# Attention by key group instead of by head pair: which four heads share one unit of work

## The chip, the cores and the metric

The kernel runs on one core of a Trainium2 chip. The time is device microseconds of one execution. A core has TensorE (PE in the profile, with its weight loads as PEld), VectorE (DVE), ScalarE (ACT), GpSimd (POOL) and SyncE (SP, which here issues most of the weight transfers). They run side by side and wait for each other by semaphores.

## The reference

Two blocks of the first kind and one of the second kind run over one sequence of 512 tokens with 1024 features. The first kind has a gated feed-forward layer, a mixing layer of three branches (sliding-window attention, a recurrence, a short convolution), and another feed-forward layer. The second kind has dilated attention in three groups, a gated delta rule and two merges. The change touches both attentions:

```python
# mixing layer, twice: 8 query heads in 2 key groups of 4, head size 64, blocks of 128 tokens
scores = einsum('bnqhgd,bnkhd->bnhgqk', qb, kb) * HEAD_DIM ** -0.5   # keys: this block and the one before
scores = where(mask, scores, -inf)
probs = softmax(concatenate([scores, sink], -1), -1)[..., :-1]
out = einsum('bnhgqk,bnkhd->bnqhgd', probs, vb)

# second kind of block, three groups with dilation 1, 4, 16, 8 heads each, a key and a value for each head
scores = einsum('brnqhd,brnkhd->brnhqk', qb, kb) * dh ** -0.5
p = exp(where(valid, scores, -inf) - m); den = sum(p)
o = einsum('brnhqk,brnkhd->brnqhd', p / den, vb)
# the three groups are then averaged with weights from m and den
```

## The kernel before, in words

Activations lie with features on the 128 partitions and the 512 tokens along the free axis. A head has 64 features, so a tile of 128 partitions holds two heads: `half(0)` is partitions 0 to 63, `half(1)` partitions 64 to 127. In the mixing layer `proj[:, j]`, j from 0 to 3, holds query head j of key group 0 in its lower half and query head j of key group 1 in its upper half; `proj[:, 4]` holds the two keys in the same way. In the dilated attention `ds_q[a][:, j]` and `ds_kv[a % 2][:, j]` hold queries and keys of eight heads in four tiles.

The attention is cut into units of one block of 128 queries and four heads: 8 units for each of the two mixing layers, 24 for the dilated attention (8 for each dilation `a`). Unit `u` has block `n = u // 2`. The rest, `u % 2`, is called `pair` in the code before: the unit takes tiles `2 * pair` and `2 * pair + 1`, both halves of each. A unit passes through these stages, each one step behind the one before:

- scores (`att_scores_pe`, L1065; `dsa_scores_pe`, L1261): TensorE contracts over the 64 features of one half and writes four heads' scores to banks 2 and 3. The loop runs over the two tiles and, inside, over the two halves `g`, so consecutive matmuls alternate between the lower and the upper half of the partitions. A unit has keys of 256 tokens (below: wide) or of 128 (narrow). In a mixing layer the two units of block 0 are narrow and six are wide; in the dilated attention six units of dilation 1 are wide, and the other 18 are narrow.
- mask, maximum (VectorE, `masked` L2529 and `dsa_masked_dve` L1325), exponentials (ScalarE, `exps` L2391 and `dsa_exps_act` L1354), in the mixing layer the division (VectorE, `divided` L2550).
- turn (`att_turn_pe`, `dsa_turn_pe`): TensorE transposes the four heads' probabilities; ScalarE copies them to `att_p` or `ds_p`.
- values (`att_pv_pe`, L1086; `dsa_pv_pe`, L1282): TensorE multiplies by 64 columns of values, so each product fills one half of the output partitions of bank 6. Again consecutive matmuls alternate between the halves. Before it the engine waits for `att_out`, the copy of the unit before out of bank 6.
- out (ScalarE, `out` L2408 and `dsa_out_act` L1370): 128 partitions by 256 columns of bank 6 are copied over the queries, which are no longer needed.

These stages are guests of the projections. A projection piece (`narrow_pe`, L1169) has two tiles of 24 matmuls each (L1183, L1184, L1185); after each tile the guests of one slot run (`att_guests_pe`, `dsa_guests_pe`): values of unit `slot - 10`, turn of unit `slot - 9`, scores of unit `slot - 7` in the mixing layer; values of `slot - 2`, turn of `slot - 1`, scores of `slot` in the dilated attention. All engines work through a fixed order written out by hand. In the mixing layer the projection has 20 slots (0 to 19), with attention guests in slots 7 to 17. In slots 15 to 18 the recurrence's own small products (L1135, L1140, L1156, L1161, L1166) follow. In even slots VectorE also splits the next weight piece into a high and a low part (L892), after ScalarE has made the high part (L885).

All matmuls of the attention are in fp32, and the trace records each as two passes; the projections are recorded as one. A transpose has one pass.

Of the kernel before, what the change touches and what calls it, by code (L numbers as in the profile page):

```python
# [127 lines left out]
def program(nc, w, out):  # L128
# [23 lines left out]
    with ExitStack() as ctx:  # L152
# [451 lines left out]
        def _(pool):  # L604
            def select(out_, pattern, base, cm, op, fill=0.0):
                pool.affine_select(out_, out_, pattern, op, fill, base=base, channel_multiplier=cm).then_inc(mask_step, 1)
                nstep[0] += 1
                pool.wait_ge(mask_step, nstep[0])
# [96 lines left out]
            def second_pool(pool):  # L705
# [18 lines left out]
                sm = sel_mix[:].rearrange("p j (h i) -> p j h i", h=2)  # L724
                for pair in range(2):
                    select(sm[:, 2 * pair:2 * pair + 2], [[-1, 2], [-2, 2], [0, HD]], -4 * pair, 1, ALU.not_equal, 1.0)
                pool.memset(pool_mark[:], 0.0).then_inc(dsa_masks, 1)
# [337 lines left out]
        def att_scores_pe(pe, l, u):  # L1065
            n, pair, U = u // 2, u % 2, 8 * l + u
            if U:
                pe.wait_ge(att_masked, U)
            wide = P if n == 0 else 2 * P
            for j in range(2):  # L1070
                for g in range(2):
                    last = pe.matmul(ps[:, 2 + g, j * 256:j * 256 + wide], proj[half(g), 2 * pair + j, n * P:(n + 1) * P],
                                     proj[half(g), 4, (n + 1) * P - wide:(n + 1) * P], start=True, stop=True)
            last.then_inc(att_scored, 1)
# [11 lines left out]
        def att_pv_pe(pe, l, u):  # L1086
            n, U = u // 2, 8 * l + u
            nk = 1 if n == 0 else 2
            if u == 0:
                pe.wait_ge(att_v_ready, l + 1)  # L1090
            pe.wait_ge(att_p_ready, U + 1)
            if U:
                pe.wait_ge(att_out, U)
            for kt in range(nk):
                for g in range(2):
                    last = pe.matmul(ps[half(g), 6, 0:256], att_v[:, n + 1 - nk + kt, half(g)], att_p[:, kt, 256 * g:256 * g + 256],
                                     start=(kt == 0), stop=(kt == nk - 1))
            last.then_inc(att_pv, 1)
# [162 lines left out]
        def dsa_scores_pe(pe, a, u):  # L1261
            n, pair, U = u // 2, u % 2, A0 + 8 * a + u
            if u == 0:
                pe.wait_ge(dsa_roped, 8 * a + 8)
            pe.wait_ge(att_masked, U)
            wide = dsa_wide(a, n)
            for j in range(2):
                for g in range(2):
                    last = pe.matmul(ps[:, 2 + g, j * 256:j * 256 + wide], ds_q[a][half(g), 2 * pair + j, n * P:(n + 1) * P],
                                     ds_kv[a % 2][half(g), 2 * pair + j, (n + 1) * P - wide:(n + 1) * P], start=True, stop=True)  # L1270
            last.then_inc(att_scored, 1)
# [10 lines left out]
        def dsa_pv_pe(pe, a, u):  # L1282
            n, pair, U = u // 2, u % 2, A0 + 8 * a + u
            nk = dsa_wide(a, n) // P
            if u == 0:
                pe.wait_ge(dsa_turn_read, 12 * (a + 1))
            pe.wait_ge(att_p_ready, U + 1)
            pe.wait_ge(att_out, U)
            for j in range(2):
                for kt in range(nk):  # L1290
                    for g in range(2):
                        last = pe.matmul(ps[half(g), 6, j * P:(j + 1) * P], ds_v[a % 2][:, 2 * pair + j, n + 1 - nk + kt, half(g)],
                                         ds_p[:, kt, (2 * g + j) * P:(2 * g + j + 1) * P], start=(kt == 0), stop=(kt == nk - 1))
            last.then_inc(att_pv, 1)
# [75 lines left out]
        def dsa_out_act(act, a, u):  # L1370
            n, pair, U = u // 2, u % 2, A0 + 8 * a + u
# [1012 lines left out]
        def mix_act(act, l):  # L2384
# [6 lines left out]
            def exps(u):  # L2391
                U, pair = 8 * l + u, u % 2
                wide = P if u < 2 else 2 * P
                act.wait_ge(att_max, U + 1)
                for i in range(4):
                    g, j = i // 2, 2 * pair + i % 2
                    act.activation(att_s[:, pair, i, 0:wide], att_s[:, pair, i, 0:wide], ACT.Exp, bias=att_nm[:, pair, i:i + 1],
                                   scale=att_rq[:, u // 2, j, g:g + 1], accum_out=att_den[:, pair, i:i + 1])
                act.activation(att_es[:, pair], att_dd[:, pair], ACT.Exp).then_inc(att_exp, 1)

# [7 lines left out]
            def out(u):  # L2408
                n, pair, U = u // 2, u % 2, 8 * l + u
                act.wait_ge(att_pv, U + 1)  # L2410
                act.activation(proj[:, 2 * pair:2 * pair + 2, n * P:(n + 1) * P], ps[:, 6, 0:256].rearrange("p (j t) -> p j t", j=2),
                               ACT.Copy).then_inc(att_out, 1)
# [105 lines left out]
        def mix_dve(dve, own, l):  # L2518
# [10 lines left out]
            def masked(u):  # L2529

                U, pair = 8 * l + u, u % 2
# [4 lines left out]
                s = att_s[:, pair, :, 0:wide]  # L2536
# [4 lines left out]
                by_group = lambda ap: ap.rearrange("p (g j) -> p g j", g=2)  # L2541
                mx = by_group(att_mx[:, pair])
                own(dve.tensor_reduce(att_mx[:, pair], s, AX.X, ALU.max))
                own(dve.tensor_tensor(mx, mx, att_rq[:, u // 2, 2 * pair:2 * pair + 2].rearrange("p j g -> p g j"), ALU.mult))
                sk = by_group(sinks[:, l])[:, :, 2 * pair:2 * pair + 2]
                own(dve.tensor_tensor(mx, mx, sk, ALU.max))
                own(dve.tensor_scalar(att_nm[:, pair], att_mx[:, pair], -1.0, None, ALU.mult))
                dve.tensor_tensor(by_group(att_dd[:, pair]), sk, by_group(att_nm[:, pair]), ALU.add).then_inc(att_max, 1)

# [300 lines left out]
```

## Time and profile before

| what | us |
|---|---|
| median of 3 runs | 3034.04 |
| lowest and highest | 3029.93, 3038.98 |
| the profiled execution | 3029.93 |
| its span in the profile | 3028.2 |
| TensorE busy | 2837.9 (94%) |
| VectorE busy | 1608.2 (53%) |
| ScalarE busy | 969.5 (32%) |
| GpSimd busy | 196.3 (6%) |

In a row of the profile, "64*128" behind a matmul is the part of the array that it uses: contracted partitions by output partitions. A start is given in us from the span's start. The modelled time of one matmul reaches into the next one, so the step from start to start tells the pace, not the duration. "Idle before" is the time that the engine waited, with the instruction that ended it.

### The profile page before, as it was taken

The page shows a single profiled execution, that of the slowest core. Times are in us where ns is not written, and L with a number is a line of the kernel's source. Part 1 is how long each engine was busy: PE and PEld are TensorE (multiplying, and loading weights), DVE is VectorE, ACT ScalarE, POOL GpSimd, SP SyncE. Part 2 cuts the span into 40 slices and gives each one's busy share as a digit, 9 for nine tenths or more (in the row PEclk, how much of TensorE's full clock was granted, in tenths as well). Part 3 has the DMA queues.
Part 4 walks back from the last instruction along what each step waited for, and adds up shares of the span by engine and source line. Part 5 has one row for each costly group of instructions (what it writes and reads, how often), then busy time and mean ns, then how long its engine had stood idle before and what let it go on. Part 6 is the DMA issues. An engine that isn't in the chain of part 4 may idle for free.

```text
span 3028.2 us, 43175 instructions
## 1 busy us (share of the span) xinstructions
PE 2837.9 (94%) x17788; PEld 2287.4 (76%) x17788; DVE 1608.2 (53%) x2074; ACT 969.5 (32%) x1461; POOL 196.3 (6%) x271
## 2 busy tenths in 40 slices
PE   6999999988999998999989888999989999968996
PEld 4888877676788887888876776888867777658775
DVE  6666565864767524333347744333355557655533
ACT  2222224522322223222335323222324445323322
POOL 2000000240000000000001400000010000023000
PEclk7999999999999999999999889999999999969998
DMA  6556452202446322232222012232222222100231
GB/s 243 199 192 208 155 171 70 73 3 84 163 163 227 134 77 84 86 116 93 84 81 74 16 43 70 84 110 95 86 90 77 77 70 70 53 1 4 73 104 42
DMA packets 45369, 298.64 MB, mean 99 GB/s; under 512 B 5664, under 2 KB 5792, under 8 KB 16800
## 3 DMA queue, kind: packets, MB, share of 16 engines
q1 hardware_dynamic: 36000, 229.31, 22.2%
q0 software_dynamic: 9216, 67.11, 6.5%
q8 instruction: 118, 1.93, 0.3%
q14 instruction: 35, 0.29, 0.0%
HBM read 294.30 MB, written 2.10 MB: 98 GB/s over the span
## 4 chain that ended last, share of the span: by engine, by line
PE 85%; DVE 11%; ACT 2%; issue 1%; DMA 0%; POOL 0%; SPq 0%; DVEq 0%; ACTq 0%; POOLq 0%
PE ps L915 17%; PE ps L916 17%; PE ps L917 17%; PE ps L1183 5%; PE ps L1185 5%; PE ps L1184 5%; PE ps L822 2%; PE ps L1490 1%; PE ps L1492 1%; PE ps L1491 1%; PE ps L785 1%; PE ps L2020 1%; PE ps L2004 1%; PE ps L2017 1%; DVE w_lo L892 1%
## 5 line engine op out<-in xcount | busy, mean ns | idle before, releaser
L915 PE MATMUL ps<-hn_hi,w_hi 128*128 128x512 f32 x1536 | 606.5, 395 | 33.6 <-DVE hn_lo L866 23.1
L916 PE MATMUL ps<-hn_lo,w_hi 128*128 128x512 f32 x1536 | 602.1, 392 | 0.0
L917 PE MATMUL ps<-hn_hi,w_lo 128*128 128x512 f32 x1536 | 601.6, 392 | 0.0
L892 DVE TENSOR_TENSOR w_lo<-w_raw,w_hi 128x2048 fp32r<-128x2048 f32 (+3 forms) x229 | 472.5, 2063 | 159.1 <-ACT w_hi L885 158.9
L885 ACT ACTIVATE w_hi<-w_raw 128x2048 fp32r<-128x2048 f32 (+3 forms) x229 | 394.4, 1722 | 115.2 <-PE ps L1185 98.5
L915 PEld LDWEIGHTS ps<-hn_hi,w_hi 128*128 128x128 f32 x1536 | 291.5, 190 | 99.5 <-issue 38.9
L1183 PE MATMUL ps<-hn_hi,w_hi 128*128 128x512 f32 x776 | 325.8, 420 | 20.5 <-DVE hn_lo L866 13.0
L916 PEld LDWEIGHTS ps<-hn_lo,w_hi 128*128 128x128 f32 x1536 | 291.5, 190 | 62.2 <-issue 1.8
L917 PEld LDWEIGHTS ps<-hn_hi,w_lo 128*128 128x128 f32 x1536 | 291.1, 190 | 61.1
L1184 PE MATMUL ps<-hn_lo,w_hi 128*128 128x512 f32 x776 | 306.8, 395 | 0.0
L1185 PE MATMUL ps<-hn_hi,w_lo 128*128 128x512 f32 x776 | 306.6, 395 | 0.0
L915 PE MATMUL ps<-act_hi,w_hi 128*128 128x512 f32 x704 | 287.2, 408 | 0.0
L916 PE MATMUL ps<-act_lo,w_hi 128*128 128x512 f32 x704 | 276.6, 393 | 0.0
L917 PE MATMUL ps<-act_hi,w_lo 128*128 128x512 f32 x704 | 276.6, 393 | 0.0
L986 ACT ACTIVATE silu<-ps 128x512 f32<-128x512 f32 x88 | 52.7, 599 | 596.9 <-PE ps L917 596.9
L1031 DVE TENSOR_TENSOR act_f<-silu,ps 128x512 f32<-128x512 f32 x88 | 60.5, 688 | 311.7 <-ACT silu L986 311.7
L813 DVE SCALAR_TENSOR_TENSOR ada_acc<-ada_w,cvec,ada_acc 128x256 f32 (+1 forms) x448 | 217.3, 485 | 16.0
L1183 PEld LDWEIGHTS ps<-hn_hi,w_hi 128*128 128x128 f32 x776 | 148.6, 191 | 70.5 <-issue 38.7
L1184 PEld LDWEIGHTS ps<-hn_lo,w_hi 128*128 128x128 f32 x776 | 148.8, 192 | 36.2 <-issue 7.4
L1185 PEld LDWEIGHTS ps<-hn_hi,w_lo 128*128 128x128 f32 x776 | 148.2, 191 | 32.6
L1058 DVE SCALAR_TENSOR_TENSOR h<-act_f,out_gain,h 128x512 f32 (+1 forms) x64 | 48.1, 752 | 227.4 <-ACT act_f L1002 227.4
L1002 ACT ACTIVATE act_f<-ps 128x512 f32<-128x512 f32 x64 | 38.3, 598 | 387.2 <-PE ps L917 387.2
(451 smaller groups left out, 3730.7 us busy)
## 6 DMA issues: line engine op xcount, KB each, us to landing
w_raw<-in_up SPq DMA_DIRECT2D x88, 1024.0 KB, 4.9
ada_w<-in_ada POOLq DMA_DIRECT2D x64, 1024.0 KB, 5.1
w_raw<-in_down SPq DMA_DIRECT2D x64, 704.0 KB, 4.0
w_raw<-in_mix_in SPq DMA_DIRECT2D x20, 1024.0 KB, 4.9
w_raw<-in_dsa_in SPq DMA_DIRECT2D x18, 1024.0 KB, 4.8
w_raw<-in_merge SPq DMA_DIRECT2D x16, 768.0 KB, 4.2
ada_first<-in_ada SPq DMA_DIRECT2D x8, 1024.0 KB, 17.1
w_raw<-in_mix_out SPq DMA_DIRECT2D x8, 1024.0 KB, 4.9
```

The lines of the kernel that those rows point to most:

```text
L813: step = dve.scalar_tensor_tensor(acc, ws[:, k], cvec[:, k:k + 1], acc, ALU.mult, ALU.add)
L822: pe.matmul(small[1], ones[:], norm_squares(n)[:, j % 2], start=(j == 0), stop=(j == KD - 1)).then_inc(sq_summed, 1)
L885: act.activation(w_hi[:, slot, 0:size], w_raw[:, slot, 0:size], ACT.Copy).then_inc(w_hi_ready, 1)
L892: dve.tensor_tensor(w_lo[:, slot, 0:size], w_raw[:, slot, 0:size], w_hi[:, slot, 0:size].bitcast(F32), ALU.subtract).then_inc(w_lo_ready, 1)
L915: pe.matmul(bank, wh, x_hi[:, k], start=(k == 0), stop=False)
L916: pe.matmul(bank, wh, x_lo[:, k], start=False, stop=False)
L917: return pe.matmul(bank, wl, x_hi[:, k], start=False, stop=(k == K - 1))
L986: act.activation(silu[:, s], main[s][0], ACT.Silu).then_inc(act_evac, 1)
L1031: dve.tensor_tensor(act_f[:, s], silu[:, s], main[s][1], ALU.mult).then_inc(act_f_ready, 1)
L1183: pe.matmul(ps[:, t], wh, hn_hi[:, k], start=(k == 0), stop=False)
L1184: pe.matmul(ps[:, t], wh, hn_lo[:, k], start=False, stop=False)
L1185: last = pe.matmul(ps[:, t], wl, hn_hi[:, k], start=False, stop=(k == KD - 1))
```

## The change

`u % 2` becomes `g`, the half. A unit now takes all four tiles j and one half of each: in the mixing layer the four query heads of one key group. The scores' four matmuls all read the same half of the partitions. The values' matmuls all write the same half of the output partitions: in the mixing layer one matmul of 512 columns for each block of keys where two of 256 stood, in the dilated attention as many of 128 columns as before. The copy out takes 64 partitions by 512 columns. As two neighbouring units now write different halves of bank 6, the values wait for the copy of two units before instead of one. VectorE's small operations have the same sizes with simpler addresses, and GpSimd makes the selection matrix `sel_mix` in one step instead of two.

```diff
-                for pair in range(2):
-                    select(sm[:, 2 * pair:2 * pair + 2], [[-1, 2], [-2, 2], [0, HD]], -4 * pair, 1, ALU.not_equal, 1.0)
+                select(sm, [[-1, PAIRS], [-4, 2], [0, HD]], 0, 1, ALU.not_equal, 1.0)
...
         def att_scores_pe(pe, l, u):
-            n, pair, U = u // 2, u % 2, 8 * l + u
+            n, g, U = u // 2, u % 2, 8 * l + u
             if U:
                 pe.wait_ge(att_masked, U)
             wide = P if n == 0 else 2 * P
-            for j in range(2):
-                for g in range(2):
-                    last = pe.matmul(ps[:, 2 + g, j * 256:j * 256 + wide], proj[half(g), 2 * pair + j, n * P:(n + 1) * P],
-                                     proj[half(g), 4, (n + 1) * P - wide:(n + 1) * P], start=True, stop=True)
+            rows = half(g)
+            for j in range(4):
+                last = pe.matmul(ps[:, 2 + j // 2, (j % 2) * 256:(j % 2) * 256 + wide], proj[rows, j, n * P:(n + 1) * P],
+                                 proj[rows, 4, (n + 1) * P - wide:(n + 1) * P], start=True, stop=True)
             last.then_inc(att_scored, 1)
...
             pe.wait_ge(att_p_ready, U + 1)
-            if U:
-                pe.wait_ge(att_out, U)
+            if U >= 2:
+                pe.wait_ge(att_out, U - 1)
+            rows = half(g)
             for kt in range(nk):
-                for g in range(2):
-                    last = pe.matmul(ps[half(g), 6, 0:256], att_v[:, n + 1 - nk + kt, half(g)], att_p[:, kt, 256 * g:256 * g + 256],
-                                     start=(kt == 0), stop=(kt == nk - 1))
+                last = pe.matmul(ps[rows, 6], att_v[:, n + 1 - nk + kt, rows], att_p[:, kt], start=(kt == 0), stop=(kt == nk - 1))
             last.then_inc(att_pv, 1)
...
         def dsa_scores_pe(pe, a, u):
...
-            for j in range(2):
-                for g in range(2):
-                    last = pe.matmul(ps[:, 2 + g, j * 256:j * 256 + wide], ds_q[a][half(g), 2 * pair + j, n * P:(n + 1) * P],
-                                     ds_kv[a % 2][half(g), 2 * pair + j, (n + 1) * P - wide:(n + 1) * P], start=True, stop=True)
+            rows = half(g)
+            for j in range(4):
+                last = pe.matmul(ps[:, 2 + j // 2, (j % 2) * 256:(j % 2) * 256 + wide], ds_q[a][rows, j, n * P:(n + 1) * P],
+                                 ds_kv[a % 2][rows, j, (n + 1) * P - wide:(n + 1) * P], start=True, stop=True)
...
         def dsa_pv_pe(pe, a, u):
...
-            pe.wait_ge(att_out, U)
-            for j in range(2):
+            pe.wait_ge(att_out, U - 1)
+            rows = half(g)
+            for j in range(4):
                 for kt in range(nk):
-                    for g in range(2):
-                        last = pe.matmul(ps[half(g), 6, j * P:(j + 1) * P], ds_v[a % 2][:, 2 * pair + j, n + 1 - nk + kt, half(g)],
-                                         ds_p[:, kt, (2 * g + j) * P:(2 * g + j + 1) * P], start=(kt == 0), stop=(kt == nk - 1))
+                    last = pe.matmul(ps[rows, 6, j * P:(j + 1) * P], ds_v[a % 2][:, j, n + 1 - nk + kt, rows],
+                                     ds_p[:, kt, j * P:(j + 1) * P], start=(kt == 0), stop=(kt == nk - 1))
...
-            act.activation(ds_q[a][:, 2 * pair:2 * pair + 2, n * P:(n + 1) * P], ps[:, 6, 0:256].rearrange("p (j t) -> p j t", j=2),
+            rows = half(g)
+            act.activation(ds_q[a][rows, :, n * P:(n + 1) * P], ps[rows, 6].rearrange("p (j t) -> p j t", j=4),
                            ACT.Copy).then_inc(att_out, 1)
```

The `out` step of the mixing layer changes in the same way, and `exps` and `masked` name their four heads `j` of the half `g`.

On TensorE, in one slot of the mixing layer whose units are wide, stand before the change (values, turn, scores, then the projection; sizes are output partitions by columns):

```order
L1096 MATMUL ps<-att_p,att_v 64x256 [waits att_out,att_p_ready]
L1096 MATMUL ps<-att_p,att_v 64x256 x3
L1083 MATMUL ps<-ident,att_s 128x128 [waits att_p_ready,att_probs]
L1083 MATMUL ps<-ident,att_s 128x128 x7
L1072 MATMUL ps<-proj 128x256 [waits att_masked]
L1072 MATMUL ps<-proj 128x256 x3
```

And at such a place with the change:

```order
L1095 MATMUL ps<-att_p,att_v 64x512 [waits att_out,att_p_ready]
L1095 MATMUL ps<-att_p,att_v 64x512
L1082 MATMUL ps<-ident,att_s 128x128 [waits att_p_ready,att_probs]
L1082 MATMUL ps<-ident,att_s 128x128 x7
L1071 MATMUL ps<-proj 128x256 [waits att_masked]
L1071 MATMUL ps<-proj 128x256 x3
```

Four value products of 256 columns are two of 512; the order of the stages stays, and so does the number of score products. That these now read one half of the partitions is not seen in such rows.

On ScalarE, in an odd slot of the mixing layer, stand before the change (the turned probabilities, the projection's copy out of its bank, the copy out of bank 6, the exponentials):

```order
L2406 ACTIVATE att_p<-ps 128x1024 [waits att_pv,att_turned]
L1384 ACTIVATE proj<-ps 128x512 [waits first_done]
L2411 ACTIVATE proj<-ps 128x2x128 [waits att_pv]
L2397 ACTIVATE att_s,att_den<-att_s,att_nm,att_rq 128x256 [waits att_max]
L2397 ACTIVATE att_s,att_den<-att_s,att_nm,att_rq 128x256 x3
```

And with it:

```order
L2404 ACTIVATE att_p<-ps 128x1024 [waits att_pv,att_turned]
L1383 ACTIVATE proj<-ps 128x512 [waits first_done]
L2409 ACTIVATE proj<-ps 64x4x128 [waits att_pv]
L2395 ACTIVATE att_s,att_den<-att_s,att_nm,att_rq 128x256 [waits att_max]
L2395 ACTIVATE att_s,att_den<-att_s,att_nm,att_rq 128x256 x3
```

Nothing moves; the copy out has half the partitions and twice the columns.

## Rows read from the trace of the kernel before

**Rows 1.** The page's first part: busy time, share of the span, instructions.

```profile
PE 2837.9 (94%) x17788; PEld 2287.4 (76%) x17788; DVE 1608.2 (53%) x2074; ACT 969.5 (32%) x1461; POOL 196.3 (6%) x271
```

**Rows 2.** The chain of waits from 2301 to 2392 us, dilated attention: shares by line.

```profile
by line: PE ps L1185 21.8%; PE ps L1184 21.8%; PE ps L1183 21.6%; PE ps L1305 9.1%; PE ps L1269 8.4%; PE ps L1292 8.0%; PE ps L1279 7.9%; PE ps L1308 1.8%
```

**Rows 3.** Busy times by stretch: length, busy of each engine, PEclk (granted clock), DMA share.

```profile
515.00:577.00 62.00, 58.78 (x316) 43.50 (x315) 49.33 (x86) 33.05 (x84) 0.00 (x0) 1.00 0.20 71
2301.00:2386.00 85.00, 85.00 (x492) 64.28 (x491) 50.59 (x58) 41.46 (x93) 0.00 (x0) 1.00 0.20 69
```

**Rows 4.** Timeline of TensorE, one slot of dilated attention: start, us, operation, xcount.

```profile
2315.61 0.66 PE L1292 MATMUL ps<-ds_p,ds_v 128*64 128x128 f32 x8
2316.19 0.66 PE L1279 MATMUL ps<-ident,ds_s 128*128 128x128 f32 x4
2316.78 1.13 PE L1269 MATMUL ps<-ds_kv,ds_q 64*128 64x256 f32 x8
2317.85 0.70 PE L1305 MATMUL ps<-ds_q,turn_half 128*128 128x512 f32 x1
```

**Rows 5.** The same timeline in two stretches of 0.03 us: passes under way there.

```profile
2317.10 0.38 PE L1269 MATMUL ps<-ds_kv,ds_q 64*128 64x256 f32 x2
2317.32 0.38 PE L1269 MATMUL ps<-ds_kv,ds_q 64*128 64x256 f32 x2
```

**Rows 6.** Timeline of TensorE in slot 16 of the second mixing layer.

```profile
1661.35 1.08 PE L1096 MATMUL ps<-att_p,att_v 128*64 128x256 f32 x8
...
1663.39 1.98 PE L1156 MATMUL ps<-proj,lora 64*128 64x512 f32 x4
1665.30 1.12 PE L1140 MATMUL ps<-rw_bonus,blk 128*128 128x512 f32 x2
```

**Rows 7.** Groups by line and shape, whole span: the passes of the attention.

```profile
L1292 PE MATMUL ps<-ds_p,ds_v 128*64 128x128 f32 x240 | 18.4, 283 | 0.0
...
L1096 PE MATMUL ps<-att_p,att_v 128*64 128x256 f32 x112 | 15.6, 394 | 0.0
L1072 PE MATMUL ps<-proj 64*128 64x256 f32 x96 | 13.6, 402 | 0.0
L1269 PE MATMUL ps<-ds_kv,ds_q 64*128 64x128 f32 x144 | 12.9, 297 | 0.0
L1269 PE MATMUL ps<-ds_kv,ds_q 64*128 64x256 f32 x48 | 6.8, 402 | 0.0
...
L1072 PE MATMUL ps<-proj 64*128 64x128 f32 x32 | 3.3, 334 | 0.0
...
L1269 PEld LDWEIGHTS ps<-ds_kv,ds_q 64*128 64x128 f32 x192 | 13.6, 186 | 4.9 <-issue 4.6
```

**Rows 8.** Waits of TensorE from 515 to 620 us: us in total, times, longest.

```profile
PE ps L1872 <- DVE rw_ed L2628: 4.3, 1, 4.3
PE ps L1083 <- DVE att_s L2557: 3.2, 3, 1.1
```

**Rows 9.** Chain of waits, first mixing layer, slots 12 and 13: start, us, what.

```profile
546.75 1.24 DVE att_s L2557
...
555.89 1.01 PE ps L1096 x8
```

**Rows 10.** Timelines of the first mixing layer's end: slot 16 (PE, DVE), later (ACT, DVE).

```profile
586.88 1.12 PE L1140 MATMUL ps<-rw_bonus,blk 128*128 128x512 f32 x2
...
588.20 0.68 DVE L2598 TENSOR_SCALAR rw_kk<-ps 128x512 f32<-128x512 f32 x1
...
603.44 1.04 ACT L2473 ACTIVATE rw_ed<-rw_ed 128x1024 f32<-128x1024 f32 x1
...
606.36 1.26 DVE L2621 COPY chunk_decay<-rw_kr 128x16 f32<-128x16 f32 x1
```

**Rows 11.** Groups of ScalarE: today's copy out, and one that has 64 partitions.

```profile
L1373 ACT ACTIVATE ds_q<-ps 128x256 f32<-128x256 f32 x24 | 9.5, 396 | 0.0
...
L2452 ACT ACTIVATE proj<-proj 64x512 f32<-64x512 f32 x2 | 1.2, 624 | 0.0
```

More of the change, by code:

```diff
@@ L1261, in dsa_scores_pe @@
         def dsa_scores_pe(pe, a, u):
-            n, pair, U = u // 2, u % 2, A0 + 8 * a + u
+            n, g, U = u // 2, u % 2, A0 + 8 * a + u
             if u == 0:
@@ L1282, in dsa_pv_pe @@
         def dsa_pv_pe(pe, a, u):
-            n, pair, U = u // 2, u % 2, A0 + 8 * a + u
+            n, g, U = u // 2, u % 2, A0 + 8 * a + u
             nk = dsa_wide(a, n) // P
@@ L1370, in dsa_out_act @@
         def dsa_out_act(act, a, u):
-            n, pair, U = u // 2, u % 2, A0 + 8 * a + u
+            n, g, U = u // 2, u % 2, A0 + 8 * a + u
             act.wait_ge(att_pv, U + 1)
-            act.activation(ds_q[a][:, 2 * pair:2 * pair + 2, n * P:(n + 1) * P], ps[:, 6, 0:256].rearrange("p (j t) -> p j t", j=2),
+            rows = half(g)
+            act.activation(ds_q[a][rows, :, n * P:(n + 1) * P], ps[rows, 6].rearrange("p (j t) -> p j t", j=4),
                            ACT.Copy).then_inc(att_out, 1)
@@ L2391, in exps @@
             def exps(u):
-                U, pair = 8 * l + u, u % 2
+                U, g = 8 * l + u, u % 2
                 wide = P if u < 2 else 2 * P
                 act.wait_ge(att_max, U + 1)
[L2395 to L2399, printed above, removed]
+                for j in range(4):
+                    act.activation(att_s[:, g, j, 0:wide], att_s[:, g, j, 0:wide], ACT.Exp, bias=att_nm[:, g, j:j + 1],
+                                   scale=att_rq[:, u // 2, j, g:g + 1], accum_out=att_den[:, g, j:j + 1])
+                act.activation(att_es[:, g], att_dd[:, g], ACT.Exp).then_inc(att_exp, 1)
             def turned(u):
@@ L2408, in out @@
             def out(u):
-                n, pair, U = u // 2, u % 2, 8 * l + u
+                n, g, U = u // 2, u % 2, 8 * l + u
                 act.wait_ge(att_pv, U + 1)
-                act.activation(proj[:, 2 * pair:2 * pair + 2, n * P:(n + 1) * P], ps[:, 6, 0:256].rearrange("p (j t) -> p j t", j=2),
+                act.activation(proj[half(g), 0:4, n * P:(n + 1) * P], ps[half(g), 6].rearrange("p (j t) -> p j t", j=4),
                                ACT.Copy).then_inc(att_out, 1)
@@ L2529, in masked @@
             def masked(u):
-                U, pair = 8 * l + u, u % 2
+                U, g = 8 * l + u, u % 2
                 wide = P if u < 2 else 2 * P
@@ L2535, in masked @@
                     dve.wait_ge(att_turned, U - 1)
-                s = att_s[:, pair, :, 0:wide]
+                s = att_s[:, g, :, 0:wide]
                 scores = ps[:, 2:4].rearrange("p b (j k) -> p (b j) k", k=256)[:, :, 0:wide]
@@ L2540, in masked @@
                 dve.wait_ge(att_masked, U + 1)
[L2541 to L2548, printed above, removed]
+                own(dve.tensor_reduce(att_mx[:, g], s, AX.X, ALU.max))
+                own(dve.tensor_tensor(att_mx[:, g], att_mx[:, g], att_rq[:, u // 2, :, g], ALU.mult))
+                sk = sinks[:, l, 4 * g:4 * g + 4]
+                own(dve.tensor_tensor(att_mx[:, g], att_mx[:, g], sk, ALU.max))
+                own(dve.tensor_scalar(att_nm[:, g], att_mx[:, g], -1.0, None, ALU.mult))
+                dve.tensor_tensor(att_dd[:, g], sk, att_nm[:, g], ALU.add).then_inc(att_max, 1)
             def divided(u):
```

2 lines of the change are left out of this document (1 added, 1 removed).

## The prediction

> **What bounds the kernel now.** I read the page's first part, then the chain of waits over the stretches in which the attention runs, then TensorE's timeline inside single slots. TensorE is busy 94% of the span [rows 1]. In the dilated attention the chain lies wholly on TensorE: the shares of its own lines sum to 100%, and VectorE and ScalarE are busy 51 and 41 of 85 us [rows 2, 3]. Whatever TensorE does more there is paid in full. In the mixing layer the chain changes hands. In odd slots it runs through TensorE's values, turn and scores; in the even slots 10, 12 and 14 it runs through VectorE and comes back to TensorE where the turn waits for the divided probabilities [rows 9]. There are three such waits, 3.2 us in all, the longest 1.1 [rows 8]. After slot 15 VectorE carries the chain to the end of the projection, and TensorE has 4.3 us to spare there [rows 8]. The granted clock is 1.00 in both kinds of stretch, the 2.4 GHz level [rows 3].
>
> The reader should then look at how the attention's passes start. In the scores of a wide unit eight passes of 256 columns start in twos: one row has two passes from 2317.10, the next two from 2317.32, so a pair takes 0.22 us [rows 5]. The two of a pair use different halves of the array, since the code alternates between the halves. The comparison that decides is with L1156: four passes of 512 columns, also 64 contracted partitions, but all in the lower half. From its start to the next operation's is 1.91 us (1663.39 to 1665.30) [rows 6]. L1269 has the same 2048 columns, alternating, and takes 1.07 us (2316.78 to 2317.85) [rows 4]. Both have about 0.2 us of start in them, so in one half a column takes 0.83 ns a pass, and in alternation half of that. The values show the same for halves of the output: eight passes of L1292 take 0.58 us from start to start, and four passes of whole-array transposes, 128 columns each as well, take 0.59 [rows 4]. Eight cost what four cost. So the alternation is a doubling of the speed that the kernel has now.
>
> **The change, part by part.** *Scores and values.* With the change all passes of a unit lie in one half, and neighbours can't run beside each other. A pass that now shares its time must be paid alone; half of the passes of each group in [rows 7] become extra time. A pass of 512 columns takes 0.43 us by L1156, so 256 columns take 0.216 and 128 take 0.108.
>
> - L1269 narrow: 144 passes, 72 more to pay x 0.108 = 7.8 us; L1269 wide: 24 x 0.216 = 5.2.
> - L1292: 120 x 0.108 = 13.0.
> - L1072 wide: 48 x 0.216 = 10.4; L1072 narrow: 16 x 0.108 = 1.7.
> - L1096: 56 x 0.216 = 12.1 (the order has two matmuls of 512 columns for four of 256; the columns streamed are the same, and none runs beside another).
>
> That is 26.0 us in the dilated attention and 24.2 in the two mixing layers, 12.1 each. For one unit the scores or the values take 0.43 us more if it is narrow, 0.86 if it is wide.
>
> *What other work hides.* Dilated attention: nothing, by [rows 2]; +26.0 us. VectorE and ScalarE wait for TensorE there, and longer slots give them more room. Mixing layer: in slots 10, 12 and 14 the values stand ahead of the turn that waits for VectorE, which counts from the end of the scores one slot earlier. Longer values eat the wait: 0.43 (unit 0 is narrow), 0.86 and 0.86, all below the 1.0 to 1.1 that is there, so 2.15 us of each layer's 12.1 cost nothing. The values of units 6 and 7, in slots 16 and 17, come when VectorE carries the chain: another 1.7 us falls into the 4.3 us of slack. One part of it comes back. In slot 16 L1140 runs behind the values of unit 6 and ends at 588.00, and VectorE takes its result at 588.20 [rows 10]. Put 0.86 later, it ends 0.66 after that; I take 0.65 us a layer on VectorE's chain. What ScalarE makes from the later small products has room: its last exponential ends at 604.48 and VectorE wants it at 606.36 [rows 10], against a delay of 1.7 with VectorE itself 0.65 later. So a layer pays 12.1 - 2.15 - 1.7 + 0.65 = 8.9 us, two pay 17.8.
>
> *The weaker wait for the copy out.* TensorE never waits for `att_out` in the stretch read: its only waits are for VectorE [rows 8]. Worth 0. It could become worth something only if the copy took several us; it takes 0.40.
>
> *The copy out.* 256 columns take 396 ns; 64 partitions by 512 columns take 624 on another line [rows 11]. 40 copies x 0.23 = 9 us more on ScalarE, which is busy 41 of 85 us [rows 3]. They stand ahead of the exponentials, which are wanted a slot later in the mixing layer and after 24 projection passes of some 0.23 us in the dilated one. Cost taken as 0; if every copy of the mixing layers were on the chain it would be 16 x 0.23 = 3.7 us. VectorE's operations keep their sizes: 0. GpSimd is busy 6% of the span [rows 1] and saves one selection step of a matrix that is made some hundred us before its use: 0.
>
> *Fewer instructions.* 28 value matmuls, so 56 passes, go away in the mixing layers. A pair of 256 columns follows the one before after 0.22 us [rows 5], which is what the columns alone take at L1156's rate (0.43 for 512); nothing is left for an overhead of a pass. I take 0. The Trainium skill's page "TensorEngine Tiling (Array Packing)", section "Instruction Overhead", gives each matmul some 60 cycles of overhead; an estimate by it, at 2.4 GHz, would be 56 x 25 ns = 1.4 us back. The rows don't bear it out for passes that follow each other.
>
> **The sum.** 26.0 + 17.8 = 43.8, say 44 us. On the profiled execution's own 3029.93 us (1.7 more than its span) that is 3073.9. The profiled execution is the fastest of the three and 4.1 us under their median of 3034.04, so on the median's scale I expect 3078 us, 1.5% slower. Its own range: 39 us if the slack in the mixing layers takes more (their waits and slack add up to 3.2 + 4.3 a layer), 50 if nothing is hidden, with 4 us either way between runs: 3070 to 3087.
>
> **The rivals.**
>
> *The mixing layers hide their share.* If VectorE's chain sets the mixing layers in every slot, only the dilated attention pays: 3034 + 26 = 3060. For it: 49 of 62 us busy for VectorE there [rows 3], and the chain's VectorE pieces. Against it: the waits found are 3.2 us, far below the 12.1 that would have to vanish, and in odd slots the values themselves lie on the chain [rows 9].
>
> *The alternation brings nothing (not slower).* If the pairs were a matter of how passes are recorded and TensorE streamed them one by one, the change costs nothing; what it removes, the tighter wait and 56 passes, decides. Place: the values of the 40 units; price: at most 0.1 us for each, what the start of a group has beyond its columns (0.2 us for two ends), so up to 4 us less: 3030 to 3034. It decides as soon as a pair takes as long as two single passes. For it: a matmul's end is modelled in the profile. Against it: the argument needs no ends; 2048 columns take 1.07 us against 1.91 between operations that wait in order [rows 4, 6].
>
> *Weight loads come into the open.* Within one half, a pass may have to wait for its weights. A load takes 186 ns [rows 7], a narrow pass 0.108. If each narrow score pass took 0.19 us, 176 passes would cost 0.08 us more: 14 us on top, 3092. Against it: in alternation each half already gets new weights every 0.108 us, since pairs follow at that pace; and the transposes, with loads of their own, run at 0.15 a pass with their group's start in it [rows 4]. The Trainium skill's page "TensorE: Matmul & The Clock Gate", section "Step-by-step: what each phase is for", says that loads are pulled ahead when the row groups don't conflict or when they go to the background buffer; by the first condition alone this rival would hold, by the second it would not.
>
> **How the numbers follow.** The forecast 78%; mixing layers hidden 9%; nothing gained from alternation 4%; open weight loads 6%; the rest is spread. The range 3062 to 3088 leaves out the case that nothing is gained from alternation, most of the open weight loads, and most of the hidden mixing layers. A measurement of this kernel can tell 0.3%, 9 us. Slower by over 0.3%: 78 + 9 + 6 and the rest's larger part, 95%. Within 0.3%: 4%. Faster: 1%.
>
> **What would show it.** Right: the scores of a wide unit take about 1.9 us from start to next operation instead of 1.07, single passes 0.216 us apart; its values about 1.87 instead of 1.01; a dilated projection piece grows by 1.7 us with two narrow units and 3.4 with two wide ones; the waits of L1083 for VectorE shrink from 3.2 us to about 1.1 for the three; the wait of L1872 shrinks from 4.3 to about 3.2. The page's chain keeps its lines, with larger shares for scores and values. Wrong: score rows that still start in pairs or last as long as now; a new wait of TensorE for ScalarE's copy out; a chain in the mixing layers whose slots have the length that they have now; a granted clock below 1.00 in the attention.

## The result, and the profile after

The changed kernel takes 3076.8 us (median of 4 runs, 3075.94 to 3081.27), the kernel before 3034.14 (4 runs, 3029.93 to 3038.98). The ratio is 1.0153, with a 95% interval of 1.0133 to 1.0175: 1.5% slower. 3078 was predicted, in 3062 to 3088.

The two medians are 42.7 us apart, which is a ratio of 1.0141. Three more executions of the changed kernel took 3082.37, 3084.08 and 3089.16 us; over all seven the medians are 47.1 us apart, and that is near the ratio of 1.0153 (46 us; its interval stands for 40 to 53).

The first part of the page, which answers [rows 1], and one slot of dilated attention in TensorE's timeline (start, us, operation, xcount), which answers [rows 4]:

```profile
PE 2896.3 (94%) x17732; PEld 2329.1 (76%) x17732; DVE 1608.6 (52%) x2074; ACT 980.8 (32%) x1461; POOL 197.4 (6%) x270
...
2338.52 1.09 PE L1290 MATMUL ps<-ds_p,ds_v 128*64 128x128 f32 x8
2339.54 0.66 PE L1277 MATMUL ps<-ident,ds_s 128*128 128x128 f32 x4
2340.13 1.99 PE L1267 MATMUL ps<-ds_kv,ds_q 64*128 64x256 f32 x8
2342.05 0.70 PE L1303 MATMUL ps<-ds_q,turn_half 128*128 128x512 f32 x1
```

The share of TensorE is 94% as before; the page's first line alone would not show that a doubling of speed was lost somewhere. The slot shows it: the transposes L1277 start 0.59 us before the scores, as before. But the narrow values take 1.02 us from start to next start (0.58 before), and the wide scores 1.92 (1.07 before). The same timeline in two stretches of 0.02 and 0.05 us shows single passes, where [rows 5] showed two at one start:

```profile
2340.13 0.48 PE L1267 MATMUL ps<-ds_kv,ds_q 64*128 64x256 f32 x1
...
2340.66 0.59 PE L1267 MATMUL ps<-ds_kv,ds_q 64*128 64x256 f32 x2
```

At 2340.35 to 2340.40 a single pass is under way; at 2340.89 there are two, of which the first started at 2340.66: one follows the other 0.22 us later, none runs beside another.

The chain of waits in the dilated attention (2323 to 2414 us), by line, answers [rows 2], and the busy times of two stretches (length, busy of PE, PEld, DVE, ACT, POOL, granted clock, DMA share, GB/s) answer [rows 3]:

```profile
by line: PE ps L1183 18.3%; PE ps L1182 18.2%; PE ps L1181 18.1%; PE ps L1267 15.1%; PE ps L1290 12.9%; PE ps L1303 9.1%; PE ps L1277 7.9%; PE ps L1306 0.6%
...
515.00:585.00 70.00, 68.96 (x296) 48.40 (x296) 49.52 (x86) 34.70 (x84) 0.87 (x1) 1.00 0.16 57
2323.00:2408.00 85.00, 85.00 (x431) 65.66 (x429) 45.07 (x53) 38.49 (x88) 0.00 (x0) 1.00 0.18 61
```

The chain is still TensorE's alone. Scores and values (L1267, L1290) had 8.4 and 8.0% of it and have 15.1 and 12.9. VectorE and ScalarE are busy for less of 85 us than before (45.1 and 38.5 us, where it was 50.6 and 41.5), since the slots are longer. The waits of TensorE in the first mixing layer, and the one operation of VectorE there that was to come late, answer [rows 8] and [rows 10]:

```profile
PE ps L1871 <- DVE rw_ed L2624: 3.3, 1, 3.3
...
PE ps L1082 <- DVE att_s L2553: 1.0, 3, 0.6
...
596.48 0.69 DVE L2594 TENSOR_SCALAR rw_kk<-ps 128x512 f32<-128x512 f32 x1 [0.64 <-PE ps L1138]
```

The three waits of the turn fell from 3.2 to 1.0 us, the one behind VectorE's chain from 4.3 to 3.3, and VectorE now waits 0.64 us for the product that it used to find ready.

The groups of the attention's passes and the copies out (busy us, mean ns), beside [rows 7] and [rows 11]:

```profile
L1290 PE MATMUL ps<-ds_p,ds_v 128*64 128x128 f32 x240 | 31.3, 278 | 0.0
L1095 PE MATMUL ps<-att_p,att_v 128*64 128x512 f32 x56 | 27.5, 607 | 0.0
L1071 PE MATMUL ps<-proj 64*128 64x256 f32 x96 | 23.9, 389 | 0.0
L1267 PE MATMUL ps<-ds_kv,ds_q 64*128 64x128 f32 x144 | 20.8, 285 | 0.0
L1267 PE MATMUL ps<-ds_kv,ds_q 64*128 64x256 f32 x48 | 11.9, 389 | 0.0
L1071 PE MATMUL ps<-proj 64*128 64x128 f32 x32 | 5.7, 330 | 0.0
...
L1372 ACT ACTIVATE ds_q<-ps 64x512 f32<-64x512 f32 x24 | 14.5, 605 | 0.3
L2409 ACT ACTIVATE proj<-ps 64x512 f32<-64x512 f32 x16 | 9.4, 589 | 0.2
```

The mean of one wide score pass hardly moves (402 to 389 ns), while the busy time of a group, which counts time once where passes lie beside each other, grows by 61 to 76%. Whoever reads only the mean finds nothing.

For the comparisons below I cut each trace at starts of TensorE's operations: from the first scores of a mixing layer to the transition behind VectorE's chain (L1872 before, L1871 after), and from the first scores of the dilated attention to its last values. Before, these pieces take 109.03, 108.98 and 254.05 us. The change adds 10.32, 8.83 and 26.08 us, 45.2 in all; the rest of the two profiled executions differs by some 4 us, in stretches that lie outside these pieces. In the variants below that rest differs by −1.0 to +10.2 us, with the largest value in a kernel (the last one) that has none of the change. Part of it goes with the granted clock, whose mean over the span is 0.950 before and 0.947 in the two kernels with the largest values; the rest isn't taken apart. The pieces are therefore the better measure of the change.

### The profile page after: what moved, and what is told of

The parts are those of the page before. It is cut to its first block, busy times and chain, and to the rows that moved or that the text cites. A ratio compares the mean times of both kernels' runs of the same rounds, so it can differ in the third digit from the quotient of the medians.

```text
span 3077.4 us, 43060 instructions
## 1 busy us (share of the span) xinstructions
PE 2896.3 (94%) x17732; PEld 2329.1 (76%) x17732; DVE 1608.6 (52%) x2074; ACT 980.8 (32%) x1461; POOL 197.4 (6%) x270
## 3 DMA queue, kind: packets, MB, share of 16 engines
q8 instruction: 117, 1.92, 0.3%
## 4 chain that ended last, share of the span: by engine, by line
PE 86%; DVE 10%; ACT 2%; issue 1%; DMA 0%; POOL 0%; SPq 0%; DVEq 0%; ACTq 0%; POOLq 0%
PE ps L914 17%; PE ps L915 17%; PE ps L916 17%; PE ps L1181 5%; PE ps L1183 5%; PE ps L1182 5%; PE ps L821 1%; PE ps L1489 1%; PE ps L1490 1%; PE ps L1491 1%; PE ps L2019 1%; PE ps L2003 1%; PE ps L784 1%; PE ps L2016 1%; PE ps L1267 1%; DVE w_lo L891 1%
```

## Experiments

The theory at first: two passes run beside each other only because neighbours in the order lie in different halves. The rivals: the partition half alone decides, or banks of the accumulator, weights, the weaker wait or the longer copy have a part. "Mixing 0, mixing 1, dilated" is in each case the difference of the three pieces to the kernel before.

**Order of the values.** The kernel before, with the loop over the halves outermost in the values of both attentions, so that all passes of one half come first.

```diff
-            for kt in range(nk):
-                for g in range(2):
+            for g in range(2):
+                for kt in range(nk):
```

> The kernel before, with nothing changed but the loops around the value matmuls: all products of the lower half of the output first, then all of the upper half. Same units, same products, same banks, same copy out. Theory (two matmuls run beside each other only if neighbours in the order use different halves): the values lose nearly all their pairs. A wide unit of dilated attention has one pair left, at the change of halves, so 15 steps of 0.108 us instead of 8, a narrow one 7 instead of 4: 10.4 us more there, 13.0 if no pair is left. In the mixing layers only units 1, 3 and 5 are on the chain, 2.0 to 2.8 us a layer. Together 14 to 19 us slower than before, 3048 to 3053 us. Rival (what costs is the grouping by key group: half-height copies, banks, waits): 0, since none of that is in here. Rival (the halves run beside each other whatever the order, as long as both are in the queue): 0.

Measured: ratio 1.0007 (0.9997 to 1.0016); pieces −0.08, +0.04, +2.73 us. That is a miss of my theory: without alternation the mixing layers lose nothing, the dilated attention a tenth of 26. The timeline of the values of one wide dilated unit, and the same in two stretches of 0.01 and 0.02 us:

```profile
2345.52 1.58 PE L1292 MATMUL ps<-ds_p,ds_v 128*64 128x128 f32 x16
...
2345.79 0.49 PE L1292 MATMUL ps<-ds_p,ds_v 128*64 128x128 f32 x3
...
2345.79 0.55 PE L1292 MATMUL ps<-ds_p,ds_v 128*64 128x128 f32 x4
```

Here eight passes of the lower half stand ahead of eight of the upper. The rows don't name the half of a pass; it is taken from the order in the code and from the starts. The upper half's first pass starts at 2346.011, just behind the start of the lower half's fifth (2346.005); the pairs begin there. The unit takes 1.51 us to the next operation instead of 1.03. The 0.49 us more are the four steps from the lower half's first pass to its fifth, the first of 0.16 us and the others of 0.11. Where each half has four passes in a row (narrow units, and the mixing layers' values by their unchanged time) nothing is lost. The order of the passes within a unit is thus not what makes the pairs. Each half takes its own passes in order, and a pass for an idle half starts although passes of the other half ahead of it haven't yet, as long as those are few.

**Order of the scores.** The same in the scores, which are never more than four passes of one half in a row.

```diff
-            for j in range(2):
-                for g in range(2):
+            for g in range(2):
+                for j in range(2):
```

> The kernel before, with nothing changed but the loops around the score matmuls: both products of the lower half of the contracted partitions first, then both of the upper half. Theory (pairs only between neighbours of different halves): 7 steps instead of 4 in every unit, so 18 x 0.33 + 6 x 0.65 = 9.8 us more in the dilated attention and 2 x 4.6 us in the mixing layers, where all scores are on the chain: 19 us slower than before, 3053 us (25 us if no pair is left). Both rivals: 0, 3034 us.

Measured: ratio 1.0 (0.9987 to 1.0013); pieces −1.60, +0.03, +0.16 us. TensorE's timeline, in a stretch of 0.05 us and over the whole of the scores:

```profile
2316.14 0.49 PE L1269 MATMUL ps<-ds_kv,ds_q 64*128 64x256 f32 x2
...
2316.14 1.14 PE L1269 MATMUL ps<-ds_kv,ds_q 64*128 64x256 f32 x8
```

Two passes from the start, eight in 1.14 us: nothing changed against [rows 4]. (The −1.60 is the clock, see below.)

**How long a run may be.** If four passes of one half may stand ahead, six must cost two steps. The values of a wide dilated unit in the kernel before, in the order six lower, eight upper, two lower (a narrow one: two, four, two).

```diff
-            for j in range(2):
-                for kt in range(nk):
-                    for g in range(2):
+            both = [(0, j, kt) for j in range(2) for kt in range(nk)]
+            first = both[:3] if nk == 2 else both[:1]
+            order = first + [(1, j, kt) for _, j, kt in both] + both[len(first):]
+            for g, j, kt in order:
+                if True:
+                    if True:
```

> The kernel before, with another order of the value matmuls of the dilated attention: in a wide unit six passes of the lower half (three matmuls), then the eight of the upper half, then the last two of the lower half; in a narrow unit two, four, two. The two runs by halves showed that neighbours needn't alternate: four passes of one half ahead of the other's cost nothing, eight held the other half back by about four steps. Theory now (each half has its own row of passes, of which about four may be under way or waiting; what comes behind in the order enters only then): two steps of 0.11 us lost in each wide unit, 1.3 us in all, nothing in the narrow ones, and the upper half starts with the lower half's third pass. Rival (a half is held back for half of the other's run): three steps, 2.0 us. Rival (a long run costs a fixed time, whatever its length): 2.7 us as with eight.

Measured, in a single execution: 3033.11 us, which tells nothing at this size; dilated +1.75 us, between the theory (1.3) and the rivals (2.0, 2.7). The timeline of one wide unit, in two stretches of some 0.01 us and whole:

```profile
2343.52 0.54 PE L1295 MATMUL ps<-ds_p,ds_v 128*64 128x128 f32 x3
...
2343.52 0.60 PE L1295 MATMUL ps<-ds_p,ds_v 128*64 128x128 f32 x4
...
2343.52 1.36 PE L1295 MATMUL ps<-ds_p,ds_v 128*64 128x128 f32 x16
2344.81 0.66 PE L1279 MATMUL ps<-ident,ds_s 128*128 128x128 f32 x4
```

The lower half's third pass starts at 2343.787, the upper's first at 2343.793: held by two passes, as the rule says. The unit takes 1.29 us, 0.27 more than before's: two steps, the first of 0.16 us, where the theory had 0.11 for each. Six units make 1.6 of the 1.75 us; the rest isn't explained. The length of the piece alone would not choose between the theory and the first rival; the place where the held pass starts does.

The trace of the kernel before had the rule in it, in a later stage. L1451 issues eight passes to partitions 32 to 39 and L1456 to partitions 0 to 7:

```profile
2650.81 1.91 PE L1451 MATMUL ps<-gd_rows,sel_pair 8*128 8x512 f32 x2
2651.67 1.22 PE L1456 MATMUL ps<-gd_rows,sel_pair 8*128 8x512 f32 x1
```

L1456 starts at 2651.67, when L1451 has started its fifth pass (the x2 are the fourth, at 2650.81, and the fifth) and three are still to come.

**Banks.** The changed kernel, with neighbouring score matmuls in different banks of the accumulator; the half stays the same.

```diff
-            for j in range(4):
+            for j in (0, 2, 1, 3):
```

> The changed kernel, with its four score matmuls in the order of tiles 0, 2, 1, 3, so that neighbours write different banks of PSUM again, as they did before the change, but still read one half of the partitions. Theory (halves of the array): no change against the changed kernel, 3077 us, 1.014 of before. Rival (neighbours ran together because they wrote different banks): the scores win their pairs back, some 25 us, 3052 us.

Measured: ratio to the kernel before 1.0165 (1.0148 to 1.0182); pieces +9.17, +8.76, +26.08. A wide unit's scores in its trace:

```profile
2341.68 1.99 PE L1267 MATMUL ps<-ds_kv,ds_q 64*128 64x256 f32 x8
```

It is the 1.99 us of the changed kernel. Other banks bring nothing back; the half decides. The median of 3083.36 us lies 6.6 above the 3076.8 of the first four executions of the changed kernel, where none was expected; no piece is longer than there, and the later executions of the changed kernel reach 3082 to 3089 as well.

**The wait for the copy out.** The changed kernel with the tight wait of the kernel before in both attentions.

```diff
-            pe.wait_ge(att_out, U - 1)
+            pe.wait_ge(att_out, U)
```

> The changed kernel, with the wait of the value matmuls for the copy out of bank 6 as tight as before the change (the unit just before instead of two before). Theory (that wait never held): no change against the changed kernel, 3077 us. Rival (the weaker wait gave something back that hides in the result): up to 0.2 us for each of 40 units, 8 us, 3085 us.

Measured: ratio to before 1.0163 (1.0146 to 1.018); pieces +8.67, +8.81, +26.08. The dilated piece has the changed kernel's length to 0.01 us. The weaker wait is worth nothing.

**The longer copy out.** The changed kernel, with ScalarE making each of the 40 copies out twice, the extra one into a spare tile ahead of the real one.

> The changed kernel, with a second copy out of bank 6, of the same size, ahead of each of the 40: 64 partitions by 512 columns into memory that nobody reads. ScalarE has 24 us more to do, and the real copy comes 0.6 us later. Theory (the copy out is off the chain, so its growth from 0.40 to 0.6 us cost nothing): no change against the changed kernel, within 2 us, most of it from slot 16 of the mixing layers if anywhere. Rival (part of the change's loss in the mixing layers is the longer copy on ScalarE, 16 copies of 0.2 us): three times that, some 10 us slower than the changed kernel.

Measured: ratio to before 1.0149 (1.0124 to 1.0173); pieces +8.71, +8.77, +26.08. ScalarE's added group in its trace:

```profile
L1071 ACT ACTIVATE dup<-ps 64x512 f32<-64x512 f32 x40 | 24.0, 599 | 0.5
```

24 us more of ScalarE, and no piece is longer than without. So the 0.2 us that each copy takes more by the change costs nothing either.

**The dilated attention alone.** Of the change only the dilated part, with the matrix that its turn uses.

> The change made in the dilated attention alone; the mixing layers stay as they were. Theory (each part costs the halves' lost company where it is on the chain): 26 us slower than before, 3060 us, ratio 1.0086, and the rest of the change, 17 to 18 us, is that of the mixing layers. Rival (the parts are not independent, or the mixing layers hide their share): 43 us, 3077 us.

Measured: 3058.48 us, ratio 1.0078 (1.0055 to 1.0102); pieces 0.00, +0.04, +26.08. The dilated attention gives 24 to 26 us of the loss, the mixing layers the rest. The two parts don't act on each other.

**Taking the turn's waits away.** The 3.2 us of L1083 in [rows 8] stand in the kernel before as well. In slots 10, 12 and 14 of the mixing layers the scores now go ahead of the turn that waits for VectorE.

```diff
-            if 0 <= at - ATT_SLOT - 2 < 8:
+            late_turn = at in (10, 12, 14)
+            if 0 <= at - ATT_SLOT - 2 < 8 and not late_turn:
...
+            if late_turn:
+                att_turn_pe(pe, l, at - ATT_SLOT - 2)
```

> The kernel before, with one pair of stages in the other order: in the mixing layers' slots 10, 12 and 14 the scores stand ahead of the turn, which waits there for VectorE's divided probabilities (three waits a layer, 3.2 us). Theory (these waits are idle time of TensorE on the chain, the same that took in 2.15 us of the change's longer values): scores of 1.07 us run inside each wait, so the waits nearly vanish and the layer gets about 3 us shorter, both together 6 us, 3027 us, 0.998 of before. Rival (VectorE's chain, not the turn, sets the slots): the next slot begins no earlier for VectorE, 0 us. Rival (the later turn makes ScalarE's copy and the next values late): 1 to 3 us slower.

Measured: 3023.78 against 3032.41 us, ratio 0.9966 (0.9953 to 0.9979); pieces −3.81, −3.82, 0.00. The waits of TensorE from 515 to 640 us:

```profile
PE ps L1875 <- DVE rw_ed L2631: 4.3, 1, 4.3
PE ps L2007 <- POOL d_bt L552: 4.1, 2, 3.2
PE ps L1984 <- ACT rw_bt L2488: 1.5, 1, 1.5
```

The turn's wait is gone from the list and the one behind VectorE's chain stands at 4.3 as before. So VectorE's chain moved forward with the scores, which is why the gain is not eaten there: 3.8 us a layer came back, 0.6 more than the 3.2 of waits. Where the 0.6 come from isn't shown. This version is 0.34% faster than the kernel before, and so faster than both.

**The end of VectorE's chain too.** The same, and in slot 16 ScalarE splits the weights ahead of the turned copy, and L1140 stands ahead of the small products on TensorE.

```diff
-            if at >= 16:
-                lora_pe(pe, l, at - 16)
...
+            if at >= 16:
+                lora_pe(pe, l, at - 16)
...
-                if 0 <= at - ATT_SLOT - 3 < 8:
+                if 0 <= at - ATT_SLOT - 3 < 8 and at != 16:
...
+                if at == 16:
+                    turned(at - ATT_SLOT - 3)
```

> The kernel with the late turn (e5), and two steps of slot 16 of the mixing layers in another order, where VectorE carries the chain to the layer's end: ScalarE makes the next weight piece's high part ahead of copying the turned probabilities, which VectorE waits 2.4 us for, and TensorE runs L1140 ahead of the four L1156 passes (1.9 us), so that VectorE's second reciprocal isn't late in its place. Theory (the tail of the layer is VectorE's chain, so only what starts it earlier counts, and the change's 0.65 us came in at L1140): up to 2.4 us less a layer than e5, 1.5 to 2.4 as ScalarE's gates come close behind; 3 to 5 us under e5, 3019 to 3021 us. Rival (TensorE or ScalarE is next in line at once): no change against e5, 3024 us.

Measured: 3021.73 against 3033.86 us, ratio 0.9957 (0.9944 to 0.9971); pieces −4.71 and −4.63 us, so 0.8 to 0.9 a layer more than without, where 1.5 to 2.4 were expected. By the ratios the two versions can't be told apart, only by the pieces, and the two edits weren't run apart. VectorE's timeline of slot 16, first with the late turn alone, then with both edits (in brackets the idle time ahead, and its releaser):

```profile
573.37 2.33 DVE L892 TENSOR_TENSOR w_lo<-w_raw,w_hi 128x2048 fp32r<-128x2048 f32 x1 [2.08 <-ACT w_hi L885]
575.62 0.15 DVE L2557 TENSOR_TENSOR att_den<-att_den,att_es 128x4 f32<-128x4 f32 x1
...
576.02 1.31 DVE L2560 TENSOR_TENSOR att_s<-att_s,att_den 128x1024 f32<-128x1024 f32 x1
```

```profile
571.62 2.28 DVE L892 TENSOR_TENSOR w_lo<-w_raw,w_hi 128x2048 fp32r<-128x2048 f32 x1
573.82 1.25 DVE L2559 TENSOR_TENSOR att_den<-att_den,att_es 128x4 f32<-128x4 f32 x1
...
575.31 1.60 DVE L2562 TENSOR_TENSOR att_s<-att_s,att_den 128x1024 f32<-128x1024 f32 x1
```

The wait for ScalarE is gone and the split starts 2.2 us earlier, counted from the layer's first scores (504.78 and 505.25 in these two traces). But the addition of four columns takes 1.25 us in place of 0.15 and the scaling 1.60 in place of 1.31, which gives 1.4 of the 2.2 back and leaves the 0.8 to 0.9 that were measured. What stands beside them is on GpSimd, again first with the late turn alone, then with both edits:

```profile
571.46 1.30 POOL L687 TENSOR_TENSOR proj<-proj 128x512 f32<-128x512 f32 x1 [148.89 <-DVE proj L1391]
```

```profile
571.88 3.17 POOL L687 TENSOR_TENSOR proj<-proj 128x512 f32<-128x512 f32 x1 [149.13 <-DVE proj L1391]
575.16 1.56 POOL L688 TENSOR_SCALAR proj<-proj,vec 128x512 f32<-128x512 f32 x1
```

With the late turn alone L687 is done before the split starts. With both edits it starts while the split runs, takes 3.17 us in place of 1.30 and ends at 575.05; the addition ends at 575.07. The second mixing layer shows the same (3.20 us, and 1649.93 against 1649.95). In the 14 other units the addition has no operation of GpSimd beside it and takes 0.15 to 0.16 us. So the earlier split met a product of GpSimd, and VectorE's addition lasted until that product was done. This is read from the rows; no run moved L687 away. The scaling takes 1.22 us with nothing of GpSimd beside it and 1.60 beside L688 and the next operation; there the rows show only the company.

## Why the prediction was right, and where it wasn't

- **The whole.** 43.8 us were predicted. Measured are 42.7 between the first medians, some 46 by the ratio, and 45.2 in the three pieces, of which 1.6 are the clock's (below). The pieces without it, 43.6, are what bears the forecast out; that the first median came within 1.2 us of the forecast 3078 is closer than executions of one kernel agree among themselves, and so partly luck.
- **Dilated attention: 26.0 predicted, 26.08 measured**, the same in five kernels that have that part of the change. It rested on half of each group's passes to be paid again at L1156's rate [rows 6], and on a chain with nothing but TensorE [rows 2]. A wide slot grew from 9.62 to 11.38 us, so a piece of two by 3.5 (3.4 predicted).
- **Mixing layers: 8.9 each predicted.** 8.83 measured in the second layer, 8.67 to 8.81 in the three variants that have it, where the clock doesn't disturb. Inside the first layer the terms hold as well: the turn's waits fall to 1.0 us (1.1 predicted), L1872's wait to 3.3 (3.2), VectorE waits 0.64 at L1140 (0.65).
- **The first mixing layer grew by 10.32, 1.4 more than predicted.** The step that missed took the granted clock as equal in both kernels; I had read it only from 515 us on [rows 3], and the layer begins at 507. The busy times of two short stretches, of before and of after, show it (the last columns are granted clock, DMA share, GB/s):

```profile
507.60:510.60 3.00, 3.00 (x12) 2.29 (x11) 2.47 (x8) 1.31 (x2) 0.00 (x0) 0.50 0.00 0
```

```profile
505.60:512.20 6.60, 6.60 (x19) 5.21 (x19) 5.10 (x9) 3.30 (x10) 0.00 (x0) 0.50 0.00 0
```

  The clock is 0.50, the level of 1.2 GHz, for 3.4 us in before and 6.8 in after. Whole-array passes of 512 columns then start 0.427 us apart instead of 0.227, so 3.4 us more at that level cost 3.4 x (1 − 0.227/0.427) = 1.6 us. Without them 8.7 remain. In the variant with the tight wait and in that with two copies the dip is 3.4 us long, and the layer grows by 8.67 and 8.71. With the banks exchanged it is 6.8 us, but 2.5 of them lie ahead of the first scores: +9.17. In the reordered scores there is none, and the layer is 1.60 us shorter. The change's own part of this layer is therefore 8.7; the rest comes from one execution to the next.
- **The explanation of the pairs was wrong in one step.** "The two of a pair use different halves of the array, since the code alternates between the halves": the halves are right, the alternation isn't the reason. Two kernels without it kept their time (ratios 1.0007 and 1.0) but for the 2.7 us of the wide values. What the kernel before has is work for both halves between two stages that use the whole array; the changed kernel has work for one. The price was right all the same, since a unit of one half leaves nothing for the other however it is ordered. It would have been wrong for a change that only reorders.
- **Fewer instructions, weaker wait, longer copy: 0 taken each.** The wait and the copy were tested apart and cost nothing. The copy takes 589 to 605 ns where 0.62 us was taken. The 56 passes less weren't tested alone. An estimate by the 60 cycles of the Trainium skill, page "TensorEngine Tiling (Array Packing)", section "Instruction Overhead", would have had 1.4 us back for them. The two mixing layers together, with the first one's clock taken out, gave 17.5 where 17.8 were forecast, which is too close to either to decide; passes of 256 columns that start 0.22 us apart, what their columns take, leave no room for it.
- **The rivals.** Hidden mixing layers fall with the pieces (8.8 us each, and 3058 us for the dilated part alone). "The alternation brings nothing" falls as a statement on time: the change costs 1.5%. Open weight loads fall: the narrow scores of the dilated attention, of which that rival speaks, start 1.09 us ahead of the next operation (0.65 before), and the narrow values 1.02 us (0.58 before). Both are 0.44 more, and the columns alone ask for 0.43.

## What to carry to other kernels

Where a matmul uses only half of the array, look in the timeline whether passes start in twos, and keep work for both halves between any two stages that use all of it; how that work is ordered matters little up to four passes of one half in a row. Compare start-to-start times, not the mean of one pass, since the mean is the same with and without neighbours. And where an engine's wait is short and comes back each slot, try to put work that is ready ahead of the instruction that waits: three scores moved ahead of three waits a layer gave 0.34%, with 3.8 us a layer for waits of 3.2. Where a change moves an operation of VectorE, look what GpSimd does in its new place: there the second reordering lost 1.1 us of the 2.2 that it won.

## What the runs showed of the hardware

- The two halves of the array each take their own passes in order. A pass for an idle half starts once no more than three passes of the other half ahead of it in the order have still to start; with eight ahead it started just after the fifth (2346.011 against 2346.005), with six just after the third (2343.793 against 2343.787), with eight passes of 512 columns in another stage just after the fifth (2651.67). All of these are fp32 matmuls of two passes each; other types weren't run.
- Different banks of the accumulator don't let two passes of the same half run beside each other (1.99 us for eight passes of 256 columns in either order).
- The granted clock fell to the lower level behind a stretch of 32 passes of 2 columns each, 3.63 us long, with which both kernels enter the attention's slots in a mixing layer; TensorE's timeline of the changed kernel there:

```profile
501.53 3.63 PE L1118 MATMUL ps<-blk,att_r 128*128 128x2 f32 x32
505.09 1.72 PE L1071 MATMUL ps<-proj 64*128 64x128 f32 x8
506.73 0.79 PE L1181 MATMUL ps<-hn_hi,w_hi 128*128 128x512 f32 x1
507.32 0.63 PE L1182 MATMUL ps<-hn_lo,w_hi 128*128 128x512 f32 x1
```

  The narrow scores take 1.72 us in place of 1.16, and the passes behind them 0.43 us apart instead of 0.227. The dip was 0, 3.4 or 6.8 us long in the executions profiled, and made up to 1.6 us of difference to the kernel before in a piece.
- VectorE's addition of 4 columns took 0.15 us in 14 of 16 units of one kernel and 1.25 in the other two, where GpSimd's product of two 128x512 tiles had started before it; the addition ended 0.02 us behind the product both times. The product itself took 3.2 us there, having started beside a VectorE operation with two inputs, and 1.30 where it had nothing beside it.
